# Layernorm affine shared between VectorE and GpSimd, and another order of emission for gMLP gate and projection tiles

### What is the reference?

```python
def gmlp_spatial_gating(h, w_in, ln_g, ln_b, w_s, b_s, w_out):
    uv = jax.nn.gelu(h @ w_in)                       # w_in: (1024, 2048)
    u, v = jnp.split(uv, 2, axis=-1)
    v = layer_norm(v, ln_g, ln_b)                    # (v - mu) * rsqrt(var + eps) * ln_g + ln_b
    v = v.reshape(bsz, nblk, 128, 8, 128)
    w_masked = jnp.where(mask[None], w_s, 0)
    sv = jnp.einsum('gij,bnjgd->bnigd', w_masked, v) + b_s   # per block of 128 frames, per group
    return (u * sv.reshape(bsz, seq, 1024)) @ w_out

m = gmlp_spatial_gating(rms_norm(h, g[0]), ...)
h = h + rms_norm(m, g[1])
f = sq_relu_mlp(rms_norm(h, g[2]), w_up[layer], w_down[layer])   # square(relu(h @ w_up)) @ w_down
h = h + rms_norm(f, g[3])
```

### What does the change do?

In `a_layer` the two elementwise operations of the layernorm's affine part (times `ln_g`, plus `ln_b`) stay on VectorE for tiles 0 and 1 and go to GpSimd for tiles 2 and 3. The gates and projections are emitted as gate 0, projection 0, gate 1, projection 1, gate 2, projection 2, gate 3; then post-norm and pre-norm of tiles 0 and 1, projection 3, the transposes of tiles 0 and 1, and the norms of tiles 2 and 3. What is computed, and in which sizes, stays as it was.

```diff
+            leng = "dve" if t < 2 else "pool"
-            S.op("dve", lambda e, pi2=pi2: e.tensor_tensor(out=pnt[pi2][:, :], in0=pnt[pi2][:, :], in1=lnt[0][:, :],
-                                                            op=ALU.mult),
+            S.op(leng, lambda e, pi2=pi2: e.tensor_tensor(out=pnt[pi2][:, :], in0=pnt[pi2][:, :], in1=lnt[0][:, :],
+                                                           op=ALU.mult),
                  reads=[("pnt", pi2), "ln0"], writes=[("pnt", pi2)])
-            S.op("dve", lambda e, pi2=pi2, t=t: e.tensor_tensor(out=vn[:, t, :], in0=pnt[pi2][:, :], in1=lnt[1][:, :],
-                                                                 op=ALU.add),
+            S.op(leng, lambda e, pi2=pi2, t=t: e.tensor_tensor(out=vn[:, t, :], in0=pnt[pi2][:, :], in1=lnt[1][:, :],
+                                                                op=ALU.add),
                  reads=[("pnt", pi2), "ln1"], writes=[XK(12 + t)])
...
-        for tl in ((0, 1), (2, 3)):
-            for t in tl:
-                ... gate matmuls of t, gate product of t, projection matmuls of t
-            for f in pend:
-                f()
-            pend = []
-            postnorm_batch(list(tl), pis, gb[0], "gb0")
-            for t, hidx in norm_batch1(list(tl)):
-                pend.append(lambda t=t, hidx=hidx: norm_part2(t, hidx, ffn_gcol))
+        for t in range(4):
+            gate_tile(t)
+            if t < 3:
+                proj_tile(t)
+        postnorm_batch([0, 1], [ppairs[0], ppairs[1]], gb[0], "gb0")
+        pendA = norm_batch1([0, 1])
+        proj_tile(3)
+        for t, hidx in pendA:
+            norm_part2(t, hidx, ffn_gcol)
+        postnorm_batch([2, 3], [ppairs[2], ppairs[3]], gb[0], "gb0")
+        pendB = norm_batch1([2, 3])
         ring_release()
         ring_release()
-        for f in pend:
-            f()
+        for t, hidx in pendB:
+            norm_part2(t, hidx, ffn_gcol)
```

More of the change, by code:

```diff
@@ L574, in a_layer @@
         gview = pairs[3].rearrange("p (g i) -> p g i", g=8)
-        pend = []
-        for tl in ((0, 1), (2, 3)):
-            pis = []
-            for t in tl:
[L579 to L601, removed]
-            for f in pend:
-                f()
-            pend = []
-            postnorm_batch(list(tl), pis, gb[0], "gb0")
-            for t, hidx in norm_batch1(list(tl)):
-                pend.append(lambda t=t, hidx=hidx: norm_part2(t, hidx, ffn_gcol))
@@ new lines, in gate_tile @@
+        def gate_tile(t):
+            for half in range(2):
+                bk = 6 + half
+                S.op("pe", lambda e, half=half, bk=bk: e.matmul(
+                    bank(bk), lhsT=ones_row[0:1, :], rhs=bsrow[0:1, half * 512:(half + 1) * 512],
+                    start=True, stop=False),
+                    reads=["ones", "bsrow"], writes=[bkey(bk)])
+                for g4 in range(4):
+                    gi = half * 4 + g4
+                    S.op("pe", lambda e, gi=gi, g4=g4, bk=bk: e.matmul(
+                        bank(bk)[:, g4 * 128:(g4 + 1) * 128], lhsT=vn[:, t, gi * 128:(gi + 1) * 128],
+                        rhs=wsT[:, l, gi, :], start=False, stop=(g4 == 3)),
+                        reads=[XK(12 + t), "wsT"], writes=[bkey(bk)])
+            S.op("dve", lambda e: e.tensor_tensor(out=actT[:, :, tile_cols(t)], in0=gview,
+                                                  in1=uT[:, :, tile_cols(t)], op=ALU.mult),
+                 reads=[bkey(6), bkey(7)] + [XK(i) for i in range(4)], writes=[("actT", t)])
@@ new lines, in proj_tile @@
+        def proj_tile(t):
+            pi = ppairs[t]
+            for half, (slab, ks) in enumerate(((slabA, kA), (slabB, kB))):
+                for kc in range(8):
+                    S.op("pe", lambda e, kc=kc, slab=slab, half=half: e.matmul(
+                        pairs[pi][:, half * 512:(half + 1) * 512], lhsT=actT[:, kc, tile_cols(t)],
+                        rhs=slab[:, kc, :], start=(kc == 0), stop=(kc == 7)),
+                        reads=[ks, ("actT", t)], writes=[bkey(2 * pi + half)])
```

### What does the profiler show before the change?

One profiled execution on the slowest core, in us unless ns is written; L12 is line 12 of the kernel. 1 busy time (PEld: TensorE's weight loads), 2 busy tenths in 40 slices (PEclk: granted clock), 3 DMA queues, 4 the chain that ended last, 5 costly groups with the idle time before them and its releaser, 6 DMA issues.

```text
span 4733.6 us, 58499 instructions; the slowest of 8 cores (4721.9 to 4733.6 us)
## 1 busy us (share of the span) xinstructions
PE 3532.6 (75%) x19760; PEld 1737.9 (37%) x19760; DVE 1603.1 (34%) x2959; ACT 1567.0 (33%) x2731; POOL 500.2 (11%) x476
## 2 busy tenths in 40 slices
PE   4869777776978586876878586877869595967768
PEld 2324333334453232333343232334344242433343
DVE  3241423325152323235252323244251414144251
ACT  3231322226262222235262323244261323254251
POOL 0111111110101111110101111110101111100101
PEclk8979888887968888887979797987879797988879
DMA  7949767681927776782918585863819494954816
GB/s 126 137 77 137 131 95 119 102 150 29 144 59 116 133 113 101 119 140 32 168 24 133 117 130 84 136 123 50 156 30 142 98 147 74 144 105 68 155 19 116
DMA packets 357867, 506.23 MB, mean 107 GB/s; under 512 B 8372, under 2 KB 270772, under 8 KB 356552
## 3 DMA queue, kind: packets, MB, share of 16 engines
q0 software_dynamic: 342272, 419.46, 59.8%
q1 hardware_dynamic: 15304, 83.04, 5.5%
HBM read 913.50 MB, written 8.39 MB: 195 GB/s over the span
## 4 chain that ended last, share of the span: by engine, by line
PE 65%; DVE 12%; ACT 10%; issue 8%; POOL 3%; DMA 1%; DVEq 1%; ACTq 0%; SPq 0%; POOLq 0%
PE PS L461 22%; PE PS L481 21%; PE PS L598 4%; POOL hcur L414 3%; PE PS L515 3%; ACT ob L372 3%; PE PS L672 3%; DVE hnT L361 2%; ACT PT L727 2%; DVE pnt L409 2%; DVE stmp L722 2%; PE PS L555 2%; PE PS L623 2%; ACT PT L724 2%; PE PS L735 2%
## 5 line engine op out<-in xcount | busy, mean ns | idle before, releaser
L461 PE MATMUL PS<-hnT,slot 128*128 128x512 bf16 x4608 | 1027.1, 387 | 27.8 <-DVE hnT L361 27.8
L481 PE MATMUL PS<-slot,X 128*128 128x512 bf16 x4608 | 997.5, 379 | 7.6 <-ACT rtmp L466 7.6
L461 PEld LDWEIGHTS PS<-hnT,slot 128*128 128x128 bf16 x4608 | 456.5, 99 | 594.4 <-issue 72.3
L357 PE MATMUL PS<-identb,hs 128*128 128x128 bf16 x1184 | 137.7, 293 | 708.1 <-ACT hs L379 684.9
L481 PEld LDWEIGHTS PS<-slot,X 128*128 128x128 bf16 x4608 | 450.3, 98 | 553.1 <-issue 11.3
L466 ACT ACTIVATE rtmp<-PS 128x512 bf16<-128x512 f32 x576 | 344.0, 597 | 748.9 <-PE PS L461 746.7
L403 ACT ACTIVATE ob<-PS 128x1024 bf16<-128x1024 f32 x144 | 147.3, 1023 | 1269.9 <-PE PS L481 931.5
L468 DVE TENSOR_TENSOR X<-rtmp 128x512 bf16<-128x512 bf16 x576 | 245.1, 426 | 810.2 <-ACT rtmp L466 810.2
L321 DVE TENSOR_SCALAR stat<-stat 128x2 f32<-128x2 f32 (+1 forms) x119 | 21.2, 178 | 1279.0 <-ACT ob L403 1149.1
L722 DVE TENSOR_TENSOR stmp<-PS,X 128x512 f32<-128x512 f32 x512 | 347.9, 689 | 176.0 <-ACT PT L727 107.8
L357 PEld LDWEIGHTS PS<-identb,hs 128*128 128x128 bf16 x1184 | 108.3, 132 | 743.8 <-issue 741.2
(11 more groups left out here) (74 smaller groups left out, 3091.9 us busy)
## 6 DMA issues: line engine op xcount, KB each, us to landing
slot<-w_up POOLq DMA_DIRECT2D x144, 1024.0 KB, 10.7
slot<-w_down POOLq DMA_DIRECT2D x144, 1024.0 KB, 9.8
slot<-a_w_in POOLq DMA_DIRECT2D x40, 1024.0 KB, 10.0
X<-rb SPq DMA_DIRECT2D x8, 4096.0 KB, 15.9
slot<-a_w_out POOLq DMA_DIRECT2D x20, 1024.0 KB, 9.9
gb<-norm_g SPq DMA_DIRECT2D x36, 512.0 KB, 5.9
slot<-b_w_q POOLq DMA_DIRECT2D x16, 1024.0 KB, 9.8
slot<-b_w_o POOLq DMA_DIRECT2D x16, 1024.0 KB, 10.1
```

The lines of the kernel that those rows point to most:

```text
L357: S.op("pe", lambda e, fc=fc: e.transpose(out=pT[:, fc, :], in_=hs[hidx][:, fc * 128:(fc + 1) * 128], identity=ident[:, :]), reads=[("hs", ...
L461: S.op("pe", lambda e, kc=kc, slab=slab, j4=j4, b=b: e.matmul(bank(b), lhsT=slab[:, kc, j4 * 128:(j4 + 1) * 128], rhs=hnT[:, kc, :], start ...
L481: S.op("pe", lambda e, slab=slab, jj=jj, j=j, half=half, pi=pi, t=t, s=s: e.matmul(pairs[pi][:, half * 512:(half + 1) * 512], lhsT=hidT[:, ...
```

### How long did it take before?

| What | Value |
|---|---|
| time, median of 4 runs | 4737.38 us (4734.18 to 5012.02) |
| profiled execution, its own time | 4735.22 us |
| its span on the slowest core | 4733.6 us (cores 4721.9 to 4733.6 us) |
| TensorE busy in matmuls | 3532.6 us (75%) |
| VectorE busy | 1603.1 us (34%) |
| ScalarE busy | 1567.0 us (33%) |
| GpSimd busy | 500.2 us (11%) |
| chain that ended last, by engine | PE 65%, DVE 12%, ACT 10%, issue 8%, POOL 3% |
| granted TensorE clock, mean of the cores | 0.848 to 0.855 |

### What happened to the run time?

New time over old: 0.979, so faster.

| What | Before | After |
|---|---|---|
| ratio, after to before | | 0.979, 95% interval [0.9753, 0.9827] |
| profiled execution, its own time | 4735.22 us | 4628.31 us |
| its span on the slowest core | 4733.6 us | 4626.7 us |
| median of all executions of one series | 4897.01 us (10 runs) | 4794.02 us (7 runs) |
| TensorE busy in matmuls | 3532.6 us (75%) | 3505.6 us (76%) |

In some executions of either kernel one die (four of the eight cores), at times both, ran at a lower clock and some per cent longer (in the execution of 4794.02 us, cores 0 to 3 took 4768.7 to 4792.4 us at a granted clock of 0.821 to 0.826, cores 4 to 7 4613.0 to 4623.7 us at 0.858 to 0.863); the medians of the series hold these, the ratio leaves them out. The ratio is what the change did: 2.1% faster. The two profiled spans differ by 106.9 us, 2.3%.

A forecast was written before the change was run, and what follows sets the result against it. TensorE was taken to wait for VectorE's order of work, 21.4 us a layer ahead of the projections. Ten layers at about 10.6 us gave 4737 - 106 = 4631 us; with a little contention 4636 us, range 4612 to 4665.

The forecast's parts named there:

- Size of the effect: Norms of tiles 2 and 3 begin earlier on VectorE, about 10.6 us a layer; ten layers give 106 us.
- The absolute time: Whole kernel: 4737 - 106 = 4631 us, a little taken off for contention, so 4636 us, range 4612 to 4665.
- Projection 0 near 74.1 us: TensorE, first gap: with tiles 2 and 3 on GpSimd, projection 0 starts near 74.1 instead of 78.95 us, 4.9 earlier.
- GpSimd done near 81 us: GpSimd's four layernorm operations, about 2.34 us each, end near 81 us, before gates 2 and 3 want them.
- Contention holds VectorE up: VectorE slows beside GpSimd: its addition had taken 2.33 us, a like operation alone 1.23; a little of the gain taken off.
- the rival by which GpSimd's work eats up the gain: GpSimd holds up VectorE 9.4 us, late norms cost 8 us; gain gone, near 4750 us; chance of slower 0.02.
- A gap of about 5 us ahead of projection 3, for the PSUM pair of tile 0: TensorE: projection 3 still needs the PSUM pair of tile 0, so about 5 us of waiting stays ahead of it.
- The norms of tiles 0 and 1 wait some 8 us: VectorE: these norms now wait for the gate product of tile 3, some 8 us after projection 1.
- The rival that counted this wait as lost in full: Follow-up with gate 3 behind these norms: 6 us a layer less, ratio 0.964 to 0.970; no chance given.
- Norms of tiles 2 and 3 near 110.3 us: VectorE: these norms begin near 110.3 us instead of 120.95, about 10.6 us a layer.

### Why was the prediction right about the change, and wrong about the median?

**Main cause.** TensorE had waited, twice in each of ten layers, for gate products that stood behind other work in VectorE's in-order queue: ahead of projection 0 for 6.8 us in five layers and 5.4 us in the other five, and ahead of projection 2 for 12.1 to 12.7 us. The change brings the first wait to 1.6 to 2.2 us and the second to 1.5 to 1.6 us, and makes a new one of 5.1 to 5.4 us. The new order alone took 4675.31 us and closed only the second gap; GpSimd's share alone took 4683.32 us and closed only the first; the kernel before took 4735.22, the change 4628.31. With all layernorm work left on VectorE, but that of tiles 2 and 3 moved behind the first gate product, the four cores that ran at the changed kernel's clock had spans of 4617.2 to 4626.5 us, as in the changed kernel (4612.6 to 4626.7). So the order is the cause; GpSimd is only one way to get it for the first gap.

**Size of the effect: right, and to the microsecond by luck.** About 10.6 us a layer, 106 us, were forecast, by carrying the first layer through and taking ten times that; the two profiles differ by 106.9 us. The forecast of 4636 us is 0.9786 of 4737.38; measured 0.979 [0.9753, 0.9827]. But the stretch from the first gate matmul to the feed-forward part gained only 9.3 us in the first layer, and up to 12.6 us in others. The first gap, taken for the same in every layer, was shorter in five of them, so that closing it saved 43 us of idle time and not 49, and the projections' matmuls took 22.1 us less, for which the forecast had no term.

**The absolute time: wrong.** The sum was a base of 4737 us, the median of the four runs known beforehand, less the 106 us; the range was 4612 to 4665 us. The median measured afterwards is 4794.02 us, outside the range. The step that failed is the first term of the sum, the base, and with it the width of the range: over ten executions, those four among them, the kernel before had a median of 4897.01 us, not 4737. One of the four was 5012.02 us, which showed that a median could lie far above. The term of the change held: in the profiled execution the changed kernel took 4628.31 us, inside the range.

**Projection 0 near 74.1 us: right.** It started at 73.12 us, 1.89 us behind its gate matmuls, in a layer whose gate matmuls came 0.9 us earlier than before.

**GpSimd done near 81 us: right.** Its four operations took 3.13, 2.34, 2.35 and 2.34 us and ended at 81.4 us; the gate matmuls of tile 2, which need them, began at 86.3 us. What did come later is the next DMA of weights, which GpSimd's queue issues behind them, at 81.33 us instead of 71.38; the profile shows no wait of TensorE for a DMA.

**Contention holds VectorE up: wrong side.** The prediction feared that GpSimd's operations would lengthen VectorE's. VectorE's operations on the affine took 1.22 to 1.23 us each, as before; GpSimd was the one to wait, 0.8 us in its first operation of each layer (3.13 instead of 2.34 us). The few us taken off the gain for it, and the rival by which GpSimd's work eats up the gain, were not borne out. The Trainium skill, in "SBUF — State Buffer", section "Who interferes with whom", says that a VectorE instruction with two SBUF inputs contends with a GpSimd instruction that reads SBUF, and that issue order decides who blocks. The trace agrees both ways: where VectorE began first (70.61 against 70.92 us) GpSimd took 3.13 us, and where GpSimd began first (99.13 against 100.27 us) VectorE's addition took 2.28 us.

**A gap of about 5 us ahead of projection 3, for the PSUM pair of tile 0: right.** 51.2 us in ten layers, 5.08 us in the first.

**The norms of tiles 0 and 1 wait some 8 us: about right.** They began 9.0 us after projection 1 ended. The rival that counted this wait as lost in full was not borne out: with gate 3 put behind these norms they began right after product 2, 8.1 us earlier counted from the layer's first gate matmul, and the kernel gained only 14.8 us, 1.5 a layer. Part of the head start went into a longer wait ahead of projection 3 (6.9 to 7.4 us a layer), so the price of the late norms alone is not shown.

**Norms of tiles 2 and 3 near 110.3 us: about right.** 110.86 us in the first layer; counted from the layer's first gate matmul, which came 0.9 us earlier than in the kernel before, that is 1.5 us late. What moved there is TensorE's clock: projection 1 took 5.18 us here and 3.61 us in the kernel before. After 1.48 us of idle time its first matmuls ran at a granted clock of 0.50, the lower level of 1.2 GHz (81.2 to 84.4 us, weight loads 0.43 us apart), and the rest at 1.00 (weight loads 0.2 us apart). Over ten layers the projections' matmul time fell all the same, from 205.9 to 183.8 us.

### What carries over to other kernels?

An engine at 34% busy can still be what another waits for: look at which instruction stands ahead of the awaited one in its queue, and whether that work is wanted yet. Try the order of emission first; here it closed both gaps, the affine part of tiles 2 and 3 put behind the first gate product, with no work moved to another engine. A stage's gain is worked out by following its chain through to the next common point, new waits included (here the reused PSUM pair); shares of busy time would not have shown it. And forecast a ratio where the absolute time of the same kernel scatters.

### What did the runs show of the hardware?

The penalty of overlapping two-input operations falls on whichever engine began later. GpSimd's first operation took 3.13 us in the first layer, beside VectorE's that began 0.31 us earlier; later ones, with VectorE on gate products that read one operand from PSUM or idle, took 2.34 us. All ten layers show the same two times. The other way round, VectorE's addition that began 1.14 us after GpSimd's took 2.28 us, where its like took 1.23 us alone.

The 16 matmuls of a projection took between 3.61 and 6.42 us in the changed kernel for the same work, and the idle time just before tells it only in part: in the first layer after 5.08 us of it 6.38 us, after 1.48 to 1.89 us either 3.61 us or 5.18 to 5.30 us. The granted clock between 60 and 135 us was 0.75 in the changed kernel (0.76 in the kernel before), against 0.86 over the whole span. The same projection was not the same from layer to layer either (projection 1: 5.18 us in the first layer, 3.61 us in the last), so a difference of 1.6 us in one layer says nothing; sums over the ten layers do.
